# Self attention: the raw accumulators are copied out of PSUM first and normalised in SBUF, and the root stands later

### Which function is being tuned?

```python
def rms_norm(x, g):
    y = x * lax.rsqrt(jnp.mean(x * x, axis=-1, keepdims=True) + EPS)
    return y * g

# differential heads, for each query block
probs = jax.nn.softmax(logits, axis=-1)
attn = probs[:, :, 0] - lam * probs[:, :, 1]
outs.append(jnp.einsum('bhqk,bkhe->bqhe', attn, v[:, :q1]))
# ... return rms_norm(o, subln_g) * (1.0 - lam_init)

# forgetting heads
probs = jax.nn.softmax(logits + decay, axis=-1)
outs.append(jnp.einsum('bhqk,bkhd->bqhd', probs, v[:, :q1]))
# ... return rms_norm(o, out_g)

x = x + mixed @ w_out          # then cross attention, then the mixture of experts
```

### What does the change do?

At a group's end VectorE copies the raw accumulators with their sums into SBUF (`raw`, rows of 129), which is what frees PSUM; then it takes one reciprocal over 8 sums, for differential heads multiplies four of them by minus lambda, multiplies all 1024 elements by the reciprocals in SBUF, and for differential heads adds the two halves. The squares read `raw`. The root R stands five steps behind a group's end where it stood three, except behind the last group of a pair (I = 3), where it stays at three. `aux` grows by 16 columns to hold the wider rows, and one gain moves with it.

```diff
--- before.py
+++ after.py
@@ -187,7 +187,7 @@
             if j == 4 * I + 3:
                 last = (p, I)
                 walk.append(("O", p, I))
-                later.append([4, "R", p, I])
+                later.append([4 if I == 3 else 6, "R", p, I])
                 if I == 3:
                     later.append([7, "T", p, I])
                 else:
@@ -304,7 +304,7 @@
     rsa = sb("rs", [128, 1024])
     bta = sb("bt", [128, 2048], BF16)
     eta = sb("et", [128, 4096], BF16)
-    aux = sb("aux", [128, 8192], BF16)
+    aux = sb("aux", [128, 8208], BF16)
     kTc = sb("kTc", [128, 4, 2, 256], BF16)
     vc = sb("vc", [128, 2, 4, 256], BF16)
     wrall = sb("wrall", [128, 12288], BF16)
@@ -329,7 +329,8 @@
     kT = big[:, 16384:32768].rearrange("p (h s) -> p h s", s=S)
     vaug = big[:, 32768:49408].rearrange("p (t h w) -> p t h w", h=8, w=130)
     kaug, qaug = aux[:, 0:2048], aux[:, 2048:4096]
-    oF = aux[:, 4096:6144].bitcast(F32)
+    raw = aux[:, 4096:6160].bitcast(F32).rearrange("p (n w) -> p n w", w=129)
+    raw4 = raw.rearrange("p (c t) w -> p c t w", t=4)
     BTh, BTl = (bta[:, 1024 * i:1024 * (i + 1)].rearrange("p (h q) -> p h q", q=256) for i in range(2))
 
     memT = aux[:, 4096:6144].rearrange("p (c n) -> p c n", n=256)
@@ -341,7 +342,7 @@
     btl = big[:, 8192:8192 + 3072].bitcast(F32).rearrange("p (h v) -> p h v", v=384)
     rbB = rsa[0:32, 0:512].rearrange("p (h n) -> p h n", n=128)
     gB = bta[:].bitcast(F32)
-    gains = [big[:, 14336:16384].bitcast(F32), big[:, 12288:14336].bitcast(F32), aux[:, 6144:8192].bitcast(F32), gB]
+    gains = [big[:, 14336:16384].bitcast(F32), big[:, 12288:14336].bitcast(F32), aux[:, 6160:8208].bitcast(F32), gB]
     xn = [ET[0], ET[1]]
     junk = ET[2]
 
@@ -367,7 +368,7 @@
     h2flat = big[:, 32768:49152]
     kflat = kTc[:].rearrange("p a b c -> p (a b c)")
     vflat = vc[:].rearrange("p a b c -> p (a b c)")
-    wgu = [mflat[:, 0:8192], wrall[:, 0:8192], h2flat[:, 0:8192], aux[:]]
+    wgu = [mflat[:, 0:8192], wrall[:, 0:8192], h2flat[:, 0:8192], aux[:, 0:8192]]
     wdn = [mflat[:, 8192:12288], wrall[:, 8192:12288], h2flat[:, 8192:12288], mflat[:, 12288:16384]]
     yb = [h2flat[:, 12288:14336].bitcast(F32), h2flat[:, 14336:16384].bitcast(F32), kflat.bitcast(F32)]
     NY = len(yb)
@@ -1400,7 +1401,6 @@
             e.tensor_copy(out=mixT[:, H:H + nh, I * 512:(I + 1) * 512],
                           in_=psb[7][:, 0:512 * nh].rearrange("p (h q) -> p h q", q=512)).then_inc(mixed.at(p, I), 1)
 
-        o4 = oF.rearrange("p (c t n) -> p c t n", c=2, t=4)
         for st in walk:
             if st[0] == "O":
                 _, p, I = st
@@ -1410,23 +1410,28 @@
                     dv.wait_ge(head_v, head_v.no(g, what))
 
                 nh = len(heads(p))
-                r4 = rcp[:].rearrange("p (c t) -> p c t", t=4)
                 dv.wait_ge(value_mm, value_mm.no(p, STEPS.index((I, 4 * I + 3))))
-                e.reciprocal(out=r4[:, :, 0:3], in_=accAB[:, :, :, 128]).then_inc(head_v.at(g, "r0"), 1)
-                e.reciprocal(out=r4[:, :, 3], in_=accC[:, :, 128]).then_inc(head_v.at(g, "r"), 1)
+                if group_no[g] >= 1:
+                    dv.wait_ge(on_done, on_done.no(*groups[group_no[g] - 1]))
+                e.tensor_copy(out=raw4[:, :, 0:3, :], in_=accAB[:, :, :, 0:129]).then_inc(acc_out.at(p, I, 0), 1)
+                e.tensor_copy(out=raw4[:, :, 3, :], in_=accC[:, :, 0:129]).then_inc(acc_out.at(p, I, 3), 1)
+                dv.wait_ge(acc_out, acc_out.no(p, I, 3))
+                e.reciprocal(out=rcp[:], in_=raw[:, :, 128]).then_inc(head_v.at(g, "r"), 1)
                 after("r")
-                e.tensor_tensor(out=o4[:, :, 0:3, :], in0=accAB[:, :, :, 0:128], in1=r4[:, :, 0:3].unsqueeze(3).broadcast_to([128, 2, 3, 128]),
-                                op=ALU.mult).then_inc(acc_out.at(p, I, 0), 1)
-                e.tensor_tensor(out=o4[:, :, 3, :], in0=accC[:, :, 0:128], in1=r4[:, :, 3].unsqueeze(2).broadcast_to([128, 2, 128]),
-                                op=ALU.mult).then_inc(acc_out.at(p, I, 3), 1)
-                dv.wait_ge(acc_out, acc_out.no(p, I, 3))
                 if p >= FOX:
-                    e.scalar_tensor_tensor(out=oF[:, 0:512], in0=oF[:, 512:1024], scalar=lams[:, 5:6], in1=oF[:, 0:512], op0=ALU.mult, op1=ALU.add).then_inc(head_v.at(g, "sub"), 1)
+                    e.tensor_scalar(out=rcp[:, 4:8], in0=rcp[:, 4:8], scalar1=lams[:, 5:6], scalar2=None, op0=ALU.mult).then_inc(head_v.at(g, "lam"), 1)
+                    after("lam")
+                e.tensor_tensor(out=raw[:, :, 0:128], in0=raw[:, :, 0:128], in1=rcp[:].unsqueeze(2).broadcast_to([128, 8, 128]),
+                                op=ALU.mult).then_inc(head_v.at(g, "o"), 1)
+                after("o")
+                if p >= FOX:
+                    e.tensor_tensor(out=raw[:, 0:4, 0:128], in0=raw[:, 4:8, 0:128], in1=raw[:, 0:4, 0:128], op=ALU.add).then_inc(head_v.at(g, "sub"), 1)
                     after("sub")
                 w = 512 * nh
-                e.tensor_tensor(out=rsa[:, 0:w], in0=oF[:, 0:w], in1=oF[:, 0:w], op=ALU.mult).then_inc(head_v.at(g, "sq"), 1)
+                sq3 = rsa[:, 0:w].rearrange("p (n w) -> p n w", w=128)
+                e.tensor_tensor(out=sq3, in0=raw[:, 0:4 * nh, 0:128], in1=raw[:, 0:4 * nh, 0:128], op=ALU.mult).then_inc(head_v.at(g, "sq"), 1)
                 after("sq")
-                e.tensor_reduce(out=hss[:, 0:4 * nh], in_=rsa[:, 0:w].rearrange("p (t n) -> p t n", n=128), axis=AX.X, op=ALU.add).then_inc(head_v.at(g, "ss"), 1)
+                e.tensor_reduce(out=hss[:, 0:4 * nh], in_=sq3, axis=AX.X, op=ALU.add).then_inc(head_v.at(g, "ss"), 1)
                 after("ss")
             elif st[0] == "R":
                 _, p, I = st
@@ -1434,7 +1439,7 @@
                 if group_no[p, I] >= 1:
                     dv.wait_ge(head_turned, head_turned.no(*groups[group_no[p, I] - 1]))
                 for n in range(4 * len(heads(p))):
-                    i = e.scalar_tensor_tensor(out=sqa[:, 128 * n:128 * (n + 1)], in0=oF[:, 128 * n:128 * (n + 1)], scalar=hss[:, 8 + n:9 + n],
+                    i = e.scalar_tensor_tensor(out=sqa[:, 128 * n:128 * (n + 1)], in0=raw[:, n, 0:128], scalar=hss[:, 8 + n:9 + n],
                                                in1=gfree[1 if p < FOX else 0], op0=ALU.mult, op1=ALU.mult)
                 i.then_inc(on_done.at(p, I), 1)
             elif st[0] == "T":
```

### Where does the old version spend its time?

The page is one execution under the profiler, slowest core; times in us unless marked ns, Lnnn a source line. Parts: engine busy times, 40 slices in busy tenths (PEclk is TensorE's granted clock), DMA queues, the critical chain, the costliest instruction groups (busy, mean ns, idle before and its releaser), DMA issues.

```text
span 1245.9 us, 20382 instructions; the slowest of 8 cores (1209.0 to 1245.9 us)
## 1 busy us (share of the span) xinstructions
PE 1014.0 (81%) x7042; PEld 541.2 (43%) x7133; DVE 535.1 (43%) x900; ACT 600.2 (48%) x970; POOL 219.3 (18%) x257
## 2 busy tenths in 40 slices
PE   1899999999898888899999789916989979989100
PEld 0455445545455555565444235513545534545000
DVE  1342543443635435437555347782323322323345
ACT  2364888767666786783444563302323332323000
POOL 1011100000000000000000000004544443441542
PEclk9799999999998998999999899957999998999655
DMA  9384997665759999999999601194699896842798
GB/s 205 106 185 89 126 122 109 118 119 103 163 120 146 126 116 134 117 125 129 123 112 108 99 1 60 61 318 176 194 332 322 244 340 221 279 150 94 222 314 306
DMA packets 51715, 203.48 MB, mean 163 GB/s; under 512 B 15227, under 2 KB 16027, under 8 KB 40096
## 3 DMA queue, kind: packets, MB, share of 16 engines
q0 software_dynamic: 32416, 130.36, 57.9%
q1 hardware_dynamic: 16560, 62.96, 14.8%
q10 hardware_dynamic: 2640, 8.85, 1.8%
HBM read 332.94 MB, written 88.34 MB: 338 GB/s over the span
## 4 chain that ended last, share of the span: by engine, by line
PE 70%; DMA 13%; DVE 6%; issue 5%; ACT 4%; POOL 1%; another core or an unknown queue 0%; DVEq 0%; ACTq 0%; POOLq 0%; SPq 0%
PE ps L1099 12%; PE ps L966 9%; PE ps L848 9%; PE ps L947 8%; PE ps L1123 5%; DMA mixT<-yrows,idxy 4%; PE ps L997 4%; PE ps L918 3%; PE ps L821 3%; PE ps L923 3%; DMA big<-wvp 2%; PE ps L926 2%; DMA aux<-wgu,idxw 2%; DMA mixT<-wgu,idxw 2%; PE ps L929 2%
## 5 line engine op out<-in xcount | busy, mean ns | idle before, releaser
L1202 ACT ACTIVATE et<-ps 128x1024 bf16<-128x1024 f32 x240 | 209.1, 897 | 90.6 <-PE ps L923 44.8
L947 PE MATMUL ps<-big,et 128*128 128x129 bf16 x1632 | 138.9, 227 | 20.4 <-DVE aux L1418 19.1
L947 PEld LDWEIGHTS ps<-big,et 128*128 128x128 bf16 x1632 | 103.9, 100 | 52.9 <-issue 51.6
L848 PE MATMUL ps<-mixT,wrall 128*128 128x512 bf16 x501 | 119.6, 379 | 2.1 <-DVE big L1385 1.5
L966 PE MATMUL ps<-wrall,mixT 128*128 128x512 bf16 x499 | 114.4, 379 | 3.8 <-DVE mixT L1474 3.0
L1140 ACT ACTIVATE et<-big 128x1024 bf16<-128x1024 f32 x50 | 52.7, 1055 | 93.4 <-DVE big L1448 73.3
L1268 ACT ACTIVATE rs<-ps 128x1024 bf16<-128x1024 bf16 x47 | 48.1, 1023 | 98.5 <-PE ps L1073 81.7
L1385 DVE SCALAR_TENSOR_TENSOR big<-ps,par_sb,rs 128x512 bf16<-128x512 f32 x64 | 48.0, 751 | 80.5 <-ACT rs L1190 80.4
L1277 ACT ACTIVATE sq<-ps 128x512 bf16<-128x512 f32 x47 | 28.1, 597 | 107.7 <-PE ps L1099 105.7
L848 PEld LDWEIGHTS ps<-mixT,wrall 128*128 128x128 bf16 x512 | 49.8, 98 | 60.2 <-issue 2.3
L966 PEld LDWEIGHTS ps<-wrall,mixT 128*128 128x128 bf16 x512 | 48.7, 98 | 59.3 <-issue 3.5
(11 more groups left out here) (245 smaller groups left out, 1745.9 us busy)
## 6 DMA issues: line engine op xcount, KB each, us to landing
wgu<-w_exp POOLq DMA_DIRECT2D x32, 1024.0 KB, 23.1
big<-x SPq DMA_DIRECT2D x32, 512.0 KB, 13.0
wdn<-w_exp POOLq DMA_DIRECT2D x16, 1024.0 KB, 22.7
yrows<-big SPq DMA_DIRECT2D x32, 512.0 KB
out<-big ACTq DMA_DIRECT2D x16, 512.0 KB
yrows<-kTc SPq DMA_DIRECT2D x15, 512.0 KB
wrall<-wqk POOLq DMA_DIRECT2D x16, 256.0 KB, 11.2
hrows<-aux SPq DMA_DIRECT2D x16, 256.0 KB, 2.0
```

Source lines behind the costliest of these rows:

```text
L848: i = e.matmul(bank, lhsT=wsl[:, c, :], rhs=hT[:, c, tg * 512:(tg + 1) * 512], start=(c == 0), stop=(c == 7))
L947: m = e.matmul(acc(c, t), lhsT=et[:, c, (i - i0) * 128:(i - i0 + 1) * 128], rhs=vaug[:, j, PAIRS[p][c], 0:129], start=(j == 0 and (t == 0 ...
L1202: e.activation(out=et[:, :, 0:ncol], in_=psS[k % 2][:, :, 0:ncol], func=AF.Exp).then_inc(exp_done.at(p, n), 1)
```

### How fast was the old version?

| | before |
|---|---|
| median of 3 runs (lowest to highest) | 1247.64 us (1241.57 to 1248.67) |
| profiled execution | 1247.07 us, its span 1245.9 us |
| spans of the cores | 1209.0 to 1245.9 us |
| busy over the span | PE 81%, ACT 48%, DVE 43%, POOL 18% |
| attention steps (L947 runs from 262.4 to 565.3 us) | about 303 us |
| busy from 262 to 570 us | PE 275.1, ACT 213.7, DVE 136.2 us |

### What was expected?

TensorE was taken to bound attention, with 19.1 us of waits for VectorE to empty accumulators. About 4.5 us gained, 5 us lost and up to 1 us at the end made 0.5 to 1 us slower: 1248 us, range 1241 to 1255.

### Did it help?

New time over old: 1.0045, so close to no change.

| | before | after |
|---|---|---|
| median of 20 runs | 1246.58 us | 1251.76 us |
| ratio | 1 | 1.0045, 95% interval 1.0031 to 1.0059 |
| profiled execution, its span | 1247.07, 1245.9 us | 1253.9, 1252.1 us |
| busy VectorE, share of the span | 535.1 us, 43% | 566.7 us, 45% |
| attention steps, mean of 8 cores | 300.9 us | 304.4 us |

The change costs between 3.9 and 7.4 us. The ratio leaves out two slow executions, 1301.22 us before and 1373.48 us after.

The account below looks back on a forecast made before the run.

Parts of the forecast that it names:

- The copy is no shorter than the multiply: Evacuation on VectorE at a group's end: copying 774 elements out of PSUM costs about the multiply of 768, 0.96 us.
- About 13 short waits shrink by 0.34 us, 4.5 us gained: TensorE's accumulator waits, some 12 ordinary and the first: without reciprocals ahead of the evacuation, each shrinks 0.34 us.
- Five long waits grow by 1.0 us, 5 us lost: Behind pairs' four-step first groups: copy starts 1.3 us later less 0.34 us, so five waits grow 1.0 us each.
- The last group adds up to 1 us: End of the last group, ahead of the output projection: the longer block may add up to 1 us.
- The later root was off the path: Root R: moving it later changes nothing in the five long waits, and elsewhere it was off the path; no gain.
- ScalarE held at its root starves TensorE, 1262 us: Attention: longer block holds ScalarE, TensorE lacks exponentials, each of 24 groups loses 0.6 us; slower by over 1%: chance 0.04.

### Why was the prediction right in its range and wrong in its sizes?

The prediction was 1248 us, from 1241 to 1255, and no change beyond 1%; the kernel took 1251.76 us against 1246.58, ratio 1.0045 (1.0031 to 1.0059). The mechanism forecast was the right one, but its sum of 0.5 to 1 us of loss was 3 to 7 us too small; that the time still fell in the range is owed to the range's width of 14 us and not to the sum.

**The main cause.** The new block takes 1.57 us longer on VectorE (5.65 us against 4.08 us at a differential pair's last group), as the normalising has become a pass of its own over 1024 elements of SBUF, 1226 ns. Behind the last group of a pair, that block and its scaling stand in VectorE's order in front of the evacuation (the emptying of the accumulators) of the four-step group which follows, and TensorE waits for that evacuation before its next AV, the matmuls of exp times values. Its five long waits, 3.00, 3.67 and three of 2.46 us before, rose to 4.20, 5.17 and 4.16 us (one of the five was 3.53 us on the slowest core). With the old block put back for the last group of each pair alone, the attention steps (first to last AV, mean of the cores) fell from 304.4 to 293.7 us and the kernel ran at 0.9925 of the kernel before; with the new block at these groups alone it ran at 1.006 and the attention steps took 307.4 us. That pair of runs shows the cause.

Step by step:

- **The copy is no shorter than the multiply: right.** 964 ns for 774 elements, against 958 ns for 768.
- **About 13 short waits shrink by 0.34 us, 4.5 us gained: too large.** The eight ordinary waits of 0.33 to 0.39 us went altogether, and the first one fell from 0.63 to 0.29 us: 3.4 us. Four of the waits that were counted (0.49, 0.34, 0.20 and 0.34 us on the slowest core) stand at the end of a pair's last group. They vanished too, but TensorE only came earlier to the long wait four steps later, whose end is set by VectorE's chain: 2.46 us became 4.16, of which 1.36 us is the longer chain (8.75 against 7.39 us) and 0.34 us is the gain handed back.
- **Five long waits grow by 1.0 us, 5 us lost: too small.** What is lost is the growth of the chain, from the start of the last group's block to TensorE's long-awaited AV: 1.36 us at the three differential pairs, and 0.9 and 0.8 us behind the two pairs of forgetting heads (8.89 and 8.98 us before, 9.76 us after), 5.7 us together. The long waits themselves grew by 1.1 to 1.7 us, as TensorE comes to them 0.3 to 0.7 us earlier. At the differential pairs two terms were mis-sized. The block grew by 1.57 us and not 1.3, as each added small operation stands in a row with the one before it (0.20 us of reciprocal take 0.31 us until the next starts). And the early start saved 0.16 us and not 0.34: before, the reciprocals had begun under the tail of the scaling, so the multiply started 0.26 us behind its end; the copy starts 0.10 us behind it. The net of the losses and the gains, 5.7 less 3.4, is 2.3 us; the attention steps took 3.5 us longer in the first pair of traces and 1.9 us in the second.
- **The last group adds up to 1 us: too small.** It added 1.6 us; with the old block put back for the very last group alone, the stretch from the last AV to the cross query projection went from 29.0 back to 27.4 us.
- **The later root was off the path: wrong, to the good side.** The kernel before with only the root moved later gave 0.9975 (0.9956 to 0.9994), and TensorE's waits for exponentials went from 9.2 us in 24 to 7.8 us in 21 on the mean of the cores.
- **ScalarE held at its root starves TensorE, 1262 us: did not come.** ScalarE does wait at the roots of the pairs' last groups, 1.74 us at one of them, but the waits for exponentials are shorter than before, 7.8 us against 9.2.

The sum, on means of two traces each: attention 301.25 to 303.95 us, 2.7 us lost, and 1.6 us at the way into the projection, 4.3 us together, within the interval of 3.9 to 7.4 us. In attention the waits at AV rose by 2.65 us and those for exponentials fell by 1.4 us; the 1.5 us that are left come together with 9 us more at TensorE's lower clock (24.6 and 24.7 us before, 35.0 and 32.5 us after). That more time at the lower clock comes with the longer waits is shown: with the long waits at 2.3 to 3.5 us (old block behind each pair's last group) it was 20.4 us, with them at 3.2 to 5.3 us (new block there alone) 32.4 us. That it costs these 1.5 us is argued, not shown by a run. So the clock, which the forecast did not name, and the root's gain, which it put at nothing, about cancel. Attention began about 1 us later in both traces of the changed kernel (258.4 and 258.7 against 257.4 and 257.5 us). The three other kernels with its buffers began at 257.7, 257.4 and 259.2 us, and from core to core of one execution the start differs by up to 8 us, so whether this belongs to the change is open.

### What carries over to other kernels?

A shorter hold on PSUM that is bought with more work on the same engine pays only where that engine's next duty on the path is far away. Look for the shortest group: there the block of the group before is not yet done, and all that was added to it delays the next evacuation. Choose the form of the block for each group, as the kernel did that kept the old block behind each pair's last group (ratio 0.9925), and don't count a shortened wait as gained when the next wait behind it ends by the engine's chain and not by the arrival of the waiter.

### What did the runs show of the hardware that was not expected?

TensorE's granted clock behind one and the same wait differs between executions and between cores. Cross attention ends with a wait of 3.05 to 3.14 us on every core in both kernels. On core 1 the clock behind it fell to 0.50, 1.2 GHz, in the trace of after (stretch, its length, busy time by engine, granted clock, DMA share, GB/s):

```profile
740.00:742.00 2.00, 2.00 (x6) 0.76 (x5) 0.69 (x1) 0.00 (x0) 0.00 (x0) 0.50 0.00 0
742.00:744.00 2.00, 2.00 (x8) 0.73 (x6) 0.00 (x0) 0.00 (x0) 0.00 (x0) 0.71 0.00 0
```

and it stayed at 2.4 GHz in that of before, where eleven matmuls stand in 2 us in place of six:

```profile
732.00:734.00 2.00, 2.00 (x11) 0.94 (x10) 0.24 (x1) 0.00 (x0) 0.00 (x0) 1.00 0.00 0
734.00:736.00 2.00, 2.00 (x11) 0.90 (x10) 0.97 (x2) 0.00 (x0) 0.00 (x0) 1.00 0.00 0
```

It is not the kernel: in the second trace of the kernel before, core 1 took 116.8 us from the last matmul of the cross query projection to the last residual matmul, at a granted 0.96, and core 4 took 119.5 us at 0.93, with the same wait of 3.05 us. The clock fell at this wait on one core of eight in the first trace of the kernel before and on five in its second, on six and on four in those of the changed kernel. The Trainium skill (TensorE: Matmul & The Clock Gate, section What's actually happening) says of the gate's timing that "it doesn't reset when your kernel starts"; the two cores are in line with that, but don't prove it. A difference of one or two microseconds in a stage that a change did not touch has to be seen in a second trace before it is put down to the change.
